# Small loads of the opening moved from SyncE's queue to ScalarE's

## The chip, the cores and the metric

One core of one Trainium2 chip. The metric is device microseconds of one execution; the number given is the median of several. Loads are started ("issued") by an engine's queue: in the kernel before, SyncE issues every load, and ScalarE a single transfer late in the kernel. Both engines' transfers run on the core's 16 DMA engines.

## The reference

Two transformer blocks, one behind the other, on x [256, 2048] in float32.

```python
# block 1
ada = silu(c) @ w_ada + b_ada                      # six rows of 2048: shift, scale, gate, twice
h = rms_norm(x, g_pre_mix) * (1 + scale_m) + shift_m
z = h @ w_in                                       # latent attention and gated linear attention
o = concat([mla(z, positions, ...), gla(z, ...)]) @ w_out
x = x + gate_m * rms_norm(o, g_post_mix)
h = rms_norm(x, g_pre_ffn) * (1 + scale_f) + shift_f
x = x + gate_f * rms_norm((silu(h @ w_gate) * (h @ w_up)) @ w_down, g_post_ffn)
# block 2
z = rms_norm(x, ln_mix_pre_2) @ w_in_2             # sparse attention with a relative bias, pooling
x = x + rms_norm(merge(nsa(z, rel_bias_2), pool(z)) @ w_mix_out_2, ln_mix_post_2)
mem_n = rms_norm(mem_2, ln_mem_2)
x = x + rms_norm(cross_attention(rms_norm(x, ln_x_pre_2), mem_n @ w_xkv_2) @ w_xo_2, ln_x_post_2)
x = x + rms_norm(ffn(rms_norm(x, ln_ffn_pre_2)), ln_ffn_post_2)
```

The positions enter through the rotary angles alone; the gains, `c` and `b_ada` are vectors of 256 to 12288 elements.

## The kernel before

The order of work on every engine is written out by hand; each engine runs its own list in order, and semaphores join them.

Weights come in slabs of 1 MB (128 partitions by 2048 floats) into `raw`, a ring of four slots. SyncE issues a slab with `slab()` (line 465) and waits, from the fifth on, until the slot's last slab is done (`slab_done`, counted up by VectorE). A slab is split for full precision: ScalarE copies it rounded into `wh` (`hi()`, line 696), VectorE writes the rest into `wl` (`lo()`, line 2278), and TensorE multiplies three times (lines 1461 to 1463). Slabs of `w_ada` are not multiplied on TensorE: VectorE weighs them by silu(c) and adds them up (`ada_part`, lines 2471 and 2479).

The opening, by engine:

- SyncE, through `load()` (line 475): the constants `CON` (532 KB, with the identity matrix and the rotary frequencies), the positions, the memory `MEM` (2 MB, rows of 8 KB), ten vectors into rows of one tile `VROW`, the bias `b_ada` into `BROW`, `rel_bias` and `onehot`, then the input `X` (2 MB, rows of 8 KB). Then slabs without a wait: 0 to 3 are parts of `w_ada` (512 rows of 2 KB each), slab 4 is of `w_xkv` and is the first that waits.
- ScalarE: waits for the vectors, makes `cT` = silu(c), writes the high parts `MTh` of the turned memory, takes the squares of X, writes the normed rows `XN`, then slab 4's `wh`.
- TensorE: waits for `con_in` and all eleven of `vec_in`, transposes `VROW` and `BROW` (lines 1518, 1519), then waits for `rel_bias_in` and transposes and multiplies the bias tables (lines 1522, 1524), then turns the memory (line 1416) and the input.
- VectorE: waits for `con_in` and `pos_in`, then computes the rotary angles in a dozen small operations, each waiting for the one before (lines 2439 to 2452), then copies the transposed vectors into `vT`, `bT` and `rbT` (lines 2456, 2458), then the relative bias row (2460), the low parts `MTl` of the memory (2363), and the slabs of `w_ada`.

So the angles stand ahead of `vT` in VectorE's list:

```python
dve.wait_ge(S("con_in"), 16)
dve.wait_ge(S("pos_in"), 16)
link(dve.tensor_copy(posf[:, :], posi[:, :]))
...
for k in range(2):
    dve.wait_ge(S("vec_turned"), k + 1)
    n = (126, 96)[k]
    dve.tensor_copy((vT, bT)[k][:, 0:n], PB[k][:, 0:n]).then_inc(S("vec_out"), 1)
```

The relative bias row is written to memory much later by ScalarE's only transfer (line 1029).

Of the kernel before, what the change touches and what calls it, by code (L numbers as in the profile page):

```python
# [22 lines left out]
P = 128  # L23
# [221 lines left out]
def build(nc, A, out):  # L245
    ctx = ExitStack()
    with ctx:
        named = {}

        def S(name):  # L250
            if name not in named:
                named[name] = ctx.enter_context(nc.semaphore(name))
            return named[name]
# [3 lines left out]
        def sb(name, shape, dt=F32):  # L257
            t = nc.alloc_sbuf_tensor_at(name, shape, dt, offset=base[0])
            base[0] += -(-4 * int(np.prod(shape[1:])) // 32) * 32
            return t  # L260

        def at(name, shape, offset, dt=F32):
            return nc.alloc_sbuf_tensor_at(name, shape, dt, offset=offset)
# [32 lines left out]
        posi = sb("posi", [P, RB], I32)  # L296
# [22 lines left out]
        VROW = at("VROW", [P, P], zb + 4 * 12928)  # L319
        BROW = at("BROW", [P, P], zb + 4 * 13056)  # L320
# [64 lines left out]
        onehot = at("onehot", [BUCKETS, SEQ], zb + 4 * 11264)  # L385
        rb16 = at("rb16", [NH, BUCKETS], zb + 4 * 11520)
# [64 lines left out]
        def _(sp):  # L451
# [22 lines left out]
            def load(name, dst, src, **how):  # L474
                sp.dma_start(dst, src, **how).then_inc(S(name), 16)

            load("con_in", CON[:, :], A["const"])
            load("pos_in", posi[:, :], A["positions"].rearrange("(r p) -> p r", p=P), allow_slow_non_contiguous=True)
            load("mem_in", MEM[:, :, :], A["mem_2"].rearrange("(r p) n -> p r n", p=P))
            at_row = 0  # L480
            for name, n in (("g_pre_mix", 16), ("g_pre_ffn", 16), ("ln_mix_pre_2", 16), ("ln_x_pre_2", 16),
                            ("ln_mem_2", 16), ("ln_ffn_pre_2", 16), ("c", 16), ("g_q", 4), ("g_kv", 2),
                            ("pool_scale_2", 8)):
                load("vec_in", VROW[at_row:at_row + n, :], A[name].rearrange("(t p) -> t p", p=P))
                at_row += n
            load("vec_in", BROW[0:96, :], A["b_ada"].rearrange("(t p) -> t p", p=P))
            load("rel_bias_in", rb16[:, :], A["rel_bias_2"])
            load("rel_bias_in", onehot[:, :], A["onehot"])
            load("x_in", X[:, :, :], A["x"].rearrange("(r p) n -> p r n", p=P))

            def ada_part(v, q, s):
# [193 lines left out]
        def _(act):  # L685
# [13 lines left out]
            def skip(n=1):  # L699
                for _ in range(n):  # L700
                    st.next(False)

            def root_table():

                act.activation(rooted[:, :], eps[:, :], ACT.Sqrt)
# [74 lines left out]
            norm_stats("x", lambda r: X[:, r, :], D)  # L780
            norm_rows("x", lambda r: X[:, r, :], lambda r: XN[:, r, :])
            skip(4)
            hi()
            for b in range(TURN_N["x"]):
# [18 lines left out]
            def z_evac(c, done):  # L803
# [3 lines left out]
                for r in range(RB):  # L807
                    act.activation(Z[:, r, c0:c0 + width], PB[z_banks(c)[r]][:, 0:width], ACT.Silu if c0 >= Z_RG else ACT.Copy)\
                        .then_inc(chunk_out, 1)

            skip(4)
            for q in range(4):
                hi()
                h_hi(q)
                for c in range(ZK):
                    if q < 3:
                        skip(len(AHEAD[c]))
                    if q == 3 and c == 2:
                        z_evac(0, st.lin - 1)
                    hi(4 * ZCH[c][1])  # L820
                    if q == 1 and c == 1:
                        act.wait_ge(S("rooted_inv"), NORMS.index("mem") + 1)
                        act.wait_ge(slab_used, 7)
                        for r in range(RB):
                            act.activation(TMP[:, r, :], PB[6 + r][:, :], ACT.Copy, scale=mem_scale(r)).then_inc(chunk_out, 1)
                if q < 3:
                    skip()
                    hi()
                    skip(2)
                if q == 1:  # L830
                    for b in range(2):
                        act.wait_ge(S("xk_turned"), b + 1)
                        f(xkT[:, 2 * b:2 * b + 2, :].rearrange("p h n -> p (h n)"), PB[6 + b][:, :], ACT.Copy, "xk_out")
# [411 lines left out]
            for m in range(STEPS):  # L1245
# [18 lines left out]
                if m == STEP_Q[-1]:  # L1264
                    act.wait_ge(S("nq_turned"), 4)
                    for k in range(4):
                        for a in range(2):
                            par = k % 2
                            dst = Z2[HD * par:HD * par + HD, k // 2, 0:NH * HD].rearrange("p (m a c) -> p a m c", m=2, a=2)[:, a, :, :]
# [2011 lines left out]
```

## Time and profile before

| | |
|---|---|
| median of 3 runs | 2636.43 us (2634.54 to 2641.06) |
| the profiled execution's own time | 2637.83 us |
| its span | 2636.0 us |
| PE (TensorE matmul) busy | 2554.2 us, 97% |
| DVE (VectorE) busy | 2048.3 us, 78% |
| ACT (ScalarE) busy | 1286.6 us, 49% |
| mean DMA rate | 216 GB/s |

The profile is of one execution, times are in us from the span's start. PE's busy time is close to the span, so the kernel as a whole is set by TensorE; the opening, where PE does not work yet, adds its length to it. "Idle before" in a timeline row is how long the engine stood still and what released it. The row of a DMA issue shows how long the issuing engine was occupied with it, not how long the data took.

### The profile page before, as it was taken

Reading aid. Unit: us, or ns where it says so; the run is one execution under the profiler, and the core shown is the slowest. Engines: PE = TensorE matmul, PEld = TensorE weight load, DVE = VectorE, ACT = ScalarE, POOL = GpSimd, SP = SyncE. Lnnn points to the kernel's source line nnn. Section 1 sums busy time; section 2 is a strip of 40 time slices with the busy share of each in tenths; the row PEclk is TensorE's granted clock in tenths of the full one; section 3 lists DMA queues with packets and bytes.
Section 4 is the critical chain, followed back from the end, with each engine's and each line's share of the span. In section 5 each row is a group of like instructions: output and inputs, shape, how many; then the busy total and the mean of one; then the engine's idle time right before and its main releaser. Section 6 shows DMA issues by size and latency. Waiting matters only on the chain.

```text
span 2636.0 us, 32160 instructions
## 1 busy us (share of the span) xinstructions
PE 2554.2 (97%) x12009; PEld 2113.2 (80%) x12009; DVE 2048.3 (78%) x2173; ACT 1286.6 (49%) x1442; POOL 0.2 (0%) x4
## 2 busy tenths in 40 slices
PE   5999999899999999999999999999999999999998
PEld 4788778788887888887998888887888888888886
DVE  7878788888888888887446666565688888888886
ACT  5235464454444445444445545444655555455554
POOL 0000000000000000000000000000000000000000
PEclk8999999999999999999999999999999999999999
DMA  9979879977776656654854444555455666566563
GB/s 331 364 274 327 323 272 342 237 280 255 248 251 211 198 191 193 200 197 142 241 169 151 146 149 156 174 194 175 160 174 194 195 200 194 191 197 200 191 194 142
DMA packets 268176, 568.24 MB, mean 216 GB/s; under 512 B 9890, under 2 KB 46624, under 8 KB 258737
## 3 DMA queue, kind: packets, MB, share of 16 engines
q1 hardware_dynamic: 266018, 563.83, 63.7%
q10 hardware_dynamic: 2064, 3.15, 1.1%
q8 instruction: 62, 1.02, 0.2%
q14 instruction: 32, 0.25, 0.0%
HBM read 561.69 MB, written 5.24 MB: 215 GB/s over the span
## 4 chain that ended last, share of the span: by engine, by line
PE 81%; DVE 6%; ACT 2%; issue 2%; DMA 1%; DVEq 0%; ACTq 0%
PE bank L1461 15%; PE bank L1463 15%; PE bank L1462 15%; PE bank L1867 9%; PE bank L1869 9%; PE bank L1868 9%; DVE wl L2278 3%; DVE TB L2278 1%; DMA raw<-in_w_ffn_up 1%; ACT wh L696 1%; PE bank L1416 1%; PE bank L2098 1%; PE bank L1835 1%; ACT wh L1096 1%; PE bank L2046 1%
## 5 line engine op out<-in xcount | busy, mean ns | idle before, releaser
L2278 DVE TENSOR_TENSOR wl<-raw,wh 128x2048 fp32r<-128x2048 f32 (+4 forms) x506 | 982.9, 1948 | 387.3 <-ACT wh L696 367.6
L696 ACT ACTIVATE wh<-raw 128x2048 fp32r<-128x2048 f32 (+4 forms) x362 | 678.7, 1875 | 933.8 <-PE bank L1463 679.0
L1461 PE MATMUL bank<-wh,XTh 128*128 128x512 f32 (+4 forms) x1368 | 531.3, 388 | 13.3 <-DVE wl L2278 13.1
L1463 PE MATMUL bank<-wh,XTl 128*128 128x512 f32 (+4 forms) x1368 | 521.7, 381 | 0.0
L1462 PE MATMUL bank<-wl,XTh 128*128 128x512 f32 (+4 forms) x1368 | 520.5, 380 | 0.0
L1867 PE MATMUL bank<-wh,XTh 128*128 128x512 f32 x920 | 363.9, 395 | 5.8 <-DVE wl L2278 4.7
L1869 PE MATMUL bank<-wh,XTl 128*128 128x512 f32 x920 | 358.6, 390 | 0.0
L1868 PE MATMUL bank<-wl,XTh 128*128 128x512 f32 x920 | 358.5, 390 | 0.0
L1461 PEld LDWEIGHTS bank<-wh,XTh 128*128 128x128 f32 x1368 | 259.5, 190 | 62.6 <-issue 15.1
L1463 PEld LDWEIGHTS bank<-wh,XTl 128*128 128x128 f32 x1368 | 258.9, 189 | 43.2
L1462 PEld LDWEIGHTS bank<-wl,XTh 128*128 128x128 f32 x1368 | 259.5, 190 | 40.6 <-issue 0.5
L1461 PE MATMUL bank<-wh,HTh 128*128 128x512 f32 x640 | 249.9, 391 | 0.0
L1463 PE MATMUL bank<-wh,HTl 128*128 128x512 f32 x640 | 249.0, 389 | 0.0
L1462 PE MATMUL bank<-wl,HTh 128*128 128x512 f32 x640 | 249.0, 389 | 0.0
L1867 PEld LDWEIGHTS bank<-wh,XTh 128*128 128x128 f32 x920 | 172.6, 188 | 53.9 <-DVE wl L2278 19.3
L1869 PEld LDWEIGHTS bank<-wh,XTl 128*128 128x128 f32 x920 | 172.7, 188 | 36.6
L1868 PEld LDWEIGHTS bank<-wl,XTh 128*128 128x128 f32 x920 | 172.8, 188 | 33.9
L1096 ACT ACTIVATE wh<-raw 128x1024 fp32r<-128x1024 f32 x144 | 148.3, 1055 | 74.5 <-PE bank L1869 74.5
L1096 ACT ACTIVATE wh<-TB 128x1024 fp32r<-128x1024 f32 x108 | 110.6, 1055 | 138.8 <-PE bank L1869 137.5
L2278 DVE TENSOR_TENSOR ROWB<-ROWB,bank 128x512 f32<-128x512 f32 x176 | 113.0, 684 | 56.7 <-PE bank L1463 54.3
L1461 PEld LDWEIGHTS bank<-wh,HTh 128*128 128x128 f32 x640 | 120.1, 188 | 25.3 <-issue 0.5
L1462 PEld LDWEIGHTS bank<-wl,HTh 128*128 128x128 f32 x640 | 120.1, 188 | 25.3 <-issue 0.5
(364 smaller groups left out, 2921.7 us busy)
## 6 DMA issues: line engine op xcount, KB each, us to landing
raw<-in_w_ada SPq DMA_DIRECT2D x96, 1024.0 KB, 6.1
raw<-in_w_in SPq DMA_DIRECT2D x48, 1024.0 KB, 5.2
raw<-in_w_ffn_gate SPq DMA_DIRECT2D x44, 1024.0 KB, 5.2
raw<-in_w_ffn_up SPq DMA_DIRECT2D x44, 1024.0 KB, 5.2
raw<-in_w_ffn_down SPq DMA_DIRECT2D x44, 1024.0 KB, 5.0
raw<-in_w_gate SPq DMA_DIRECT2D x44, 1024.0 KB, 5.1
raw<-in_w_up SPq DMA_DIRECT2D x44, 1024.0 KB, 5.2
raw<-in_w_down SPq DMA_DIRECT2D x44, 1024.0 KB, 5.0
```

The costliest lines, as they stand in the source:

```text
L696: act.activation(wh[:, st.lin % 2, 0:width], raw[:, st.raw % 4, 0:width], ACT.Copy).then_inc(hi_made, 1)
L1096: ins = act.activation(wh[:, st.lin % 2, 1024 * half:1024 * half + 1024], src, ACT.Copy)
L1416: mm = pe.transpose(PB[turn_bank(name, b)][:, SEQ * k + P * r:SEQ * k + P * r + P], src(r, 2 * b + k), ident)
L1461: pe.matmul(out_, hi_t[:, k, rows], w[0][:, q, :], start=first and q == 0, stop=False)
L1462: pe.matmul(out_, hi_t[:, k, rows], w[1][:, q, :], start=False, stop=False)
L1463: mm = pe.matmul(out_, lo_t[:, k, rows], w[0][:, q, :], start=False, stop=last and q == n - 1)
L1835: mm = pe.transpose(PB[4 + b][:, SEQ * q + P * r:SEQ * q + P * r + P], HROW[:, r, P * (2 * b + q):P * (2 * b + q) + P], ident)
L1867: pe.matmul(PB[bank][:, :], xh(q), w_[0][:, cols], start=first and q == 0, stop=False, skip_group_check=True)
L1868: pe.matmul(PB[bank][:, :], xh(q), w_[1][:, cols], start=False, stop=False, skip_group_check=True)
L1869: mm = pe.matmul(PB[bank][:, :], xl(q), w_[0][:, cols], start=False, stop=True, skip_group_check=True)
L2046: pe.matmul(PB[2 + u % 2][:, 0:2 * nk].rearrange("p (b n) -> p b n", b=2), QT(i, par, r), KT2(g, nk), start=True, stop=True).then_inc(S("n ...
L2278: return dve.tensor_tensor(out_, a, b, op)
```

## The change

Fourteen loads leave SyncE's list and are issued by ScalarE at the start of its own, ahead of all its other work: the ten vectors, `b_ada`, `rel_bias`, `onehot`, and last the positions, which were SyncE's second load. SyncE issues the constants, the memory, the input and the slabs one after another. Nothing else changes; the semaphores and what waits for them are the same.

```diff
--- before.py
+++ after.py
@@ -475,17 +475,7 @@
                 sp.dma_start(dst, src, **how).then_inc(S(name), 16)
 
             load("con_in", CON[:, :], A["const"])
-            load("pos_in", posi[:, :], A["positions"].rearrange("(r p) -> p r", p=P), allow_slow_non_contiguous=True)
             load("mem_in", MEM[:, :, :], A["mem_2"].rearrange("(r p) n -> p r n", p=P))
-            at_row = 0
-            for name, n in (("g_pre_mix", 16), ("g_pre_ffn", 16), ("ln_mix_pre_2", 16), ("ln_x_pre_2", 16),
-                            ("ln_mem_2", 16), ("ln_ffn_pre_2", 16), ("c", 16), ("g_q", 4), ("g_kv", 2),
-                            ("pool_scale_2", 8)):
-                load("vec_in", VROW[at_row:at_row + n, :], A[name].rearrange("(t p) -> t p", p=P))
-                at_row += n
-            load("vec_in", BROW[0:96, :], A["b_ada"].rearrange("(t p) -> t p", p=P))
-            load("rel_bias_in", rb16[:, :], A["rel_bias_2"])
-            load("rel_bias_in", onehot[:, :], A["onehot"])
             load("x_in", X[:, :, :], A["x"].rearrange("(r p) n -> p r n", p=P))
 
             def ada_part(v, q, s):
@@ -699,6 +689,21 @@
             def skip(n=1):
                 for _ in range(n):
                     st.next(False)
+
+            def load(name, dst, src, **how):
+                act.dma_start(dst, src, **how).then_inc(S(name), 16)
+
+
+            at_row = 0
+            for name, n in (("g_pre_mix", 16), ("g_pre_ffn", 16), ("ln_mix_pre_2", 16), ("ln_x_pre_2", 16),
+                            ("ln_mem_2", 16), ("ln_ffn_pre_2", 16), ("c", 16), ("g_q", 4), ("g_kv", 2),
+                            ("pool_scale_2", 8)):
+                load("vec_in", VROW[at_row:at_row + n, :], A[name].rearrange("(t p) -> t p", p=P))
+                at_row += n
+            load("vec_in", BROW[0:96, :], A["b_ada"].rearrange("(t p) -> t p", p=P))
+            load("rel_bias_in", rb16[:, :], A["rel_bias_2"])
+            load("rel_bias_in", onehot[:, :], A["onehot"])
+            load("pos_in", posi[:, :], A["positions"].rearrange("(r p) -> p r", p=P), allow_slow_non_contiguous=True)
 
             def root_table():
```

## Rows read from the trace of the kernel before

**Rows 1.** The page, busy time, share of the span and instructions of each engine.

```profile
PE 2554.2 (97%) x12009; PEld 2113.2 (80%) x12009; DVE 2048.3 (78%) x2173; ACT 1286.6 (49%) x1442; POOL 0.2 (0%) x4
```

**Rows 2.** Windows: us, busy of PE, PEld, DVE, ACT, POOL; PEclk, DMA share, GB/s.

```profile
26.00:30.00 4.00, 0.00 (x0) 0.00 (x0) 3.96 (x8) 3.55 (x5) 0.00 (x0) 0.69 0.80 251
...
36.00:60.00 24.00, 19.49 (x81) 17.01 (x80) 22.17 (x36) 12.40 (x18) 0.00 (x0) 0.71 1.03 373
```

**Rows 3.** Timeline, all engines, 0 to 45 us.

```profile
0.74 0.38 SPq L475 DMA_DIRECT2D CON<-in_const  x1
...
2.16 0.47 SPq L475 DMA_DIRECT2D VROW<-in_g_pre_mix  x1
...
5.66 0.17 DVE L2439 CAST posf<-posi 128x2 f32<-128x2 int32 x1 [4.76 <-DMA posi<-in_positions]
5.85 0.42 SPq L475 DMA_DIRECT2D VROW<-in_c  x1
...
6.84 0.23 SPq L475 DMA_DIRECT2D VROW<-in_g_kv  x1
...
8.71 0.43 SPq L475 DMA_DIRECT2D X<-in_x  x1
...
9.16 0.23 DVE L2452 TENSOR_SCALAR ang<-ropes 128x128 f32<-128x128 f32 x1
...
14.37 0.45 PE L1518 MATMUL bank<-CON,VROW 126*128 126x126 f32 x1 [14.37 <-DMA BROW<-in_b_ada]
...
14.85 0.29 DVE L2456 COPY vT<-bank 128x126 f32<-128x126 f32 x1 [5.46 <-PE bank L1518]
...
18.59 6.43 DVE L2363 SCALAR_TENSOR_TENSOR MTl<-bank,vT,MTh 128x256 fp32r<-128x256 f32 x16 [1.54 <-ACT MTh L689]
...
24.94 0.87 DVE L2471 TENSOR_SCALAR ACC<-raw,cT 128x512 f32<-128x512 f32 x2
...
27.16 0.37 SPq L465 DMA_DIRECT2D raw<-in_w_xkv  x1
...
32.51 1.91 ACT L696 ACTIVATE wh<-raw 128x2048 fp32r<-128x2048 f32 x1 [0.60 <-DMA raw<-in_w_xkv]
...
36.40 2.29 DVE L2278 TENSOR_TENSOR wl<-raw,wh 128x2048 fp32r<-128x2048 f32 x1
```

**Rows 4.** DMA issues, 0 to 60 us: count, KB, us to landing.

```profile
CON<-in_const SPq DMA_DIRECT2D x1, 532.0 KB, 3.5
...
posi<-in_positions SPq DMA_DIRECT2D x1, 1.0 KB, 4.4
```

**Rows 5.** Two issues of SyncE's timeline; packets moved until 10.2, 15.1, 17.9 us.

```profile
10.24 4.85 SPq L465 DMA_DIRECT2D raw<-in_w_ada  x1
15.13 2.79 SPq L465 DMA_DIRECT2D raw<-in_w_ada  x1
...
DMA packets 767, 2.50 MB, mean 245 GB/s; under 512 B 341, under 2 KB 405, under 8 KB 533
...
DMA packets 1305, 4.20 MB, mean 278 GB/s; under 512 B 495, under 2 KB 749, under 8 KB 877
...
DMA packets 1616, 5.32 MB, mean 297 GB/s; under 512 B 508, under 2 KB 762, under 8 KB 1105
```

**Rows 6.** DMA queues, 4:5, 5:9 us; ScalarE's only issue; queues 491.1:491.9 us.

```profile
DMA packets 102, 0.05 MB, mean 50 GB/s; under 512 B 96, under 2 KB 96, under 8 KB 96
...
q1 hardware_dynamic: 102, 0.05, 46.2%
...
q1 hardware_dynamic: 189, 1.41, 89.4%
...
489.70 0.67 ACTq L1029 DMA_DIRECT2D rel_scratch<-relrow  x1
...
q10 hardware_dynamic: 55, 0.08, 70.0%
q1 hardware_dynamic: 44, 0.07, 23.3%
```

## Prediction

> **What bounds the kernel now.** I read the page first: TensorE is busy for 97% of the span [rows 1], so over the whole kernel only PE's time counts, and a load matters only where PE or what feeds it stands still. The change touches nothing but the start, so I went to the timeline of the first 40 us [rows 3]. The reader is to follow one chain there. PE does nothing until 14.37 us, when the last of the small vectors lands. VectorE copies the transposed vectors out at 14.85, TensorE turns the memory, and from 18.59 VectorE works almost without a pause: the low parts of the memory until 25.0, then the first adaLN slabs from 24.94, the first `lo()` at 36.40. VectorE is what sets the pace, since slabs 4 and up are issued only when it has released a slot: slab 4 goes out at 27.16, where slab 0 is finished. The DMA engines show the same: 0.80 busy in 26 to 30 us, where slots are missing, and 1.03 in 36 to 60 [rows 2]. Every later event hangs on this chain, none on the clock of the launch. So the price of the change is the shift of one event, the copy of `vT` at 14.85 us, carried unshortened to the end.
>
> Two things must be there before that copy. One is the vector loads and their transposes (14.37 plus 0.5). The other is hidden today: VectorE is in order, and ahead of the copy stands the rope arithmetic, which begins when the positions land (5.66) and ends at 9.16 + 0.23 = 9.39, so it takes 3.73 us [rows 3]. It has 14.85 - 9.39 = 5.46 us of slack. Positions in use later than 5.66 + 5.46 = 11.1 us move everything.
>
> **The change, part by part.** *SyncE.* Fourteen issues leave the queue: the positions, ten vectors, the bias row, two tables. The input goes out right behind the memory, at about 1.7 us instead of 8.71, and slabs 0 to 3 follow. This gains nothing on the chain. The memory is needed after the vectors. Slab 0 is first read at 24.94, long after its slot in a queue that moves 0.40 MB per us, and VectorE comes to it from other work without a wait. The one place where ScalarE waits for an early slab is 0.60 us at 32.51 for slab 4, and VectorE's `lo()` for it starts at 36.40 directly after other work, so even that is covered [rows 3]. Cover lost would need these loads more than 10 us later, and they get earlier.
>
> *ScalarE.* It has nothing to do before the vectors are out, so the issuing itself is free. Issuing thirteen loads took SyncE 8.71 - 2.16 = 6.55 us, 0.5 each [rows 3]. The positions are now the fourteenth: issued at about 0.74 + 6.55 = 7.3 us instead of 1.18, if nothing holds the issues up. They landed 4.4 us after their issue; the constants 3.5 us [rows 4].
>
> *What may hold the issues up.* SyncE's issue of slab 2 began at 10.24 and lasted 4.85 us, that of slab 3 lasted 2.79, against some 0.4 for others, and neither waits for a semaphore [rows 5]. I counted what was outstanding. CON is 128 rows, the positions 256 elements, MEM and X 256 rows each, the small loads 270 rows, a slab 512 rows, and each transfer has a closing packet on each engine it uses, 16 for a large one. Issued through slab 2: 2988 packets, of which 1305 had moved when its issue returned; through slab 3: 3516, of which 1616 had moved. That leaves 1683 and 1900, or 105 and 119 per DMA engine. When slab 1 went in unheld, 106 were left. So an issue stands while a hundred-odd packets per engine are outstanding. After the change CON, MEM, X and slabs 0 and 1 are 1744 packets, 109 per engine, all issued by some 3.1 us; slab 2 then stands. Slab 3's issue returns when 2800 - 1900 = 900 packets have moved, at the earliest count: CON, MEM and X (688, 4.74 MB) and 212 rows of 2 KB, together 5.2 MB; by the other count, 1683, 5.6 MB. CON's 0.54 MB are in by 4.2 us; the rest at (5.32 - 4.20) MB in 2.8 us, 0.40 MB per us [rows 5], takes to 15.8 or 16.9 us.
>
> *If ScalarE's issues stand with SyncE's.* No row shows an issue from ScalarE while SyncE's stands; the only one in the run falls outside [rows 6]. It put in 3 MB, 129 packets per engine, in 0.67 us, more than SyncE's queue held when it was stopped, so a plain limit per queue is not all there is. I take blocking as a little likelier than not. ScalarE then gets five issues out by 3.1 us and one between slabs 2 and 3. Eight are left at 15.8, from `c` to the positions; on SyncE the seven ahead took 8.71 - 5.85 = 2.86 us. Positions issued 18.7, landed 3.5 us later at 22.2, rope begun 22.2 + 0.1, ended 26.0, copy of `vT` at 26.05: **11.2 us later**. Bounds: with issues of 0.23 us, as the shortest row has, and ScalarE getting in twice more, 9; with 16.9 us and a landing of 4.4, 13.
>
> The Trainium skill, "Perfetto Trace Analysis", section "DMA Instruction — HWDGE (DVE, Sync)", says that one descriptor generator is locked for exclusive use by one sequencer until all its descriptors are made, and that the profiled issue holds both the wait for the lock and the generation. By that rule a stalled slab issue stands in ScalarE's way and the sum is the 11.2 us; without it, the 3.5 us of the next part. This trace agrees so far as the held issues go; on the lock between two engines no run here speaks yet.
>
> **The rivals.** *The queues are independent, not slower (the other side).* The positions are issued at 7.3 us. At best they land 4.4 us later, 11.7, in use 0.6 us past the slack: +0.7. At worst they alternate with the rows of X. In rows 6 the two queues moved 55 and 44 packets side by side, about one for one. In 4 to 5 us 102 packets took 46.2% of 16 us, 7.4 us; six of 8 KB at 0.33 leave 0.06 us for a small one; in 5 to 9 us 172 rows of 8 KB and 17 small ones took 57.2 us, 0.33 us each. The busiest engine gets 49 packets from ScalarE's queue, closing ones counted, 17 of them the positions'. Six fit before MEM starts at 4.2; until X is through at 14.7 (4.2 MB at 0.40) 27 turns of 0.39 us go by; the last 16 beside rows of 2 KB (0.08 + 0.06) end at 16.9: copy at 20.8, +6. I take +3.5, the middle: 2639.9 us. It decides where the positions are in use before 19.0 us, 7.9 us (0.3%) past the slack. For it speaks that ScalarE's transfer was being served 1.4 us after its issue at 489.70, with SyncE's packets in the same engines [rows 6].
>
> *The earlier loads pay, or the positions are not late.* With all ScalarE issues as short as the 0.23 us of `g_kv`, at a step of 0.25, the positions go out at 4.0 and land at 8.4, the copy comes at 12.2: -2.6 us, 2633.8. Against it: only the loads of few rows were that short. A gain of 0.3% would need the copy at 6.9 us, and the rope work alone ends later than that even behind positions landed at 5.66.
>
> *The shift is lost or grows further on.* DMA is full from 36 us on and PE's clock moves between its levels; a start in another phase could change a few us either way. No row makes that likely; it is in the range.
>
> **How the numbers follow.** The profiled execution took 2637.83 us (span 2636.0), the median of the runs is 2636.43; the shift is added to the median: 2636.4 + 11.2 = 2647.6 us. Chances: blocking 0.52, independent 0.40, positions not late 0.05, something else 0.03. Blocking alone gives 2645 to 2650; the range takes in the independent case down to +1: 2637 to 2650. 0.3% is 7.9 us, about what a measurement here can tell from no change. Of the blocking case a fifth falls under it (more turns for ScalarE, an earlier release), so slower 0.43; same 0.54, from the independent case, the not-late case and that fifth; faster 0.03. The classes and the point differ because the blocking case lies just above the bound.
>
> **What would show it.** In the profile after, ScalarE's issues: some of several us, side by side with SyncE's slab 2 and 3, mean blocking; an even row of 0.4 us each means independence. The wait of `posf` for the positions: until about 22 us, 12 to 17 us, or under 11. The rope arithmetic must end directly at the copy of `vT`; if the copy waits for PE instead, the vectors were later than the positions and my choice of the last load is wrong. The distance from that copy to slab 4's issue (14.85 to 27.16, 12.3 us) should stay. The prediction fails if this distance changes, if SyncE's issues are not held with 109 packets per engine outstanding, or if ScalarE's go through beside them.

## The result: slower by 0.23%, inside the forecast range, by another mechanism

| | median, us | runs | lowest to highest |
|---|---|---|---|
| before | 2639.12 | 9 | 2634.54 to 2643.05 |
| after | 2646.18 | 9 | 2639.82 to 2647.87 |

The ratio is 1.0023, 95% interval 1.0015 to 1.0031: about 6 us more. It is below the 0.3% that the prediction called slower, and clear of no change by its interval. The forecast time was 2647.6, from a shift of 11.2 us. Two single executions far from all others, one of `rows_2k` (9015.5 us) and one of `small_first` (3185.27 us), are left out of the ratios below.

The page of the changed kernel shows nothing of this in its totals; PE is as busy as in [rows 1].

```profile
PE 2555.0 (97%) x12009; PEld 2111.5 (80%) x12009; DVE 2047.8 (78%) x2173; ACT 1286.9 (49%) x1442; POOL 0.2 (0%) x4
```

The timeline of its first 45 us, the rows that answer to [rows 3]:

```profile
0.74 0.39 SPq L475 DMA_DIRECT2D CON<-in_const  x1
0.75 0.42 ACTq L694 DMA_DIRECT2D VROW<-in_g_pre_mix  x1
...
1.18 0.43 SPq L475 DMA_DIRECT2D MEM<-in_mem  x1
...
1.66 0.47 SPq L475 DMA_DIRECT2D X<-in_x  x1
...
4.98 0.24 ACTq L694 DMA_DIRECT2D VROW<-in_g_kv  x1
...
6.86 0.46 ACTq L694 DMA_DIRECT2D posi<-in_positions  x1
...
13.95 0.44 PE L1523 MATMUL bank<-CON,VROW 126*128 126x126 f32 x1 [13.95 <-DMA BROW<-in_b_ada]
...
17.67 0.17 DVE L2444 CAST posf<-posi 128x2 f32<-128x2 int32 x1 [16.77 <-DMA posi<-in_positions]
...
21.17 0.23 DVE L2457 TENSOR_SCALAR ang<-ropes 128x128 f32<-128x128 f32 x1
21.31 0.28 DVE L2461 COPY vT<-bank 128x126 f32<-128x126 f32 x1
...
22.84 6.45 PE L1421 MATMUL bank<-CON,MEM 128*128 128x128 f32 x32
...
25.04 6.54 DVE L2368 SCALAR_TENSOR_TENSOR MTl<-bank,vT,MTh 128x256 fp32r<-128x256 f32 x16 [1.54 <-ACT MTh L679]
...
33.72 0.37 SPq L465 DMA_DIRECT2D raw<-in_w_xkv  x1
```

Read it along the chain. The bias row, the last vector, is in at 13.95 us, 0.4 earlier than before. The positions come into use at 17.67 instead of 5.66. The rope work follows, and the copy of `vT` starts at 21.31, directly behind it: its row has no idle time, where before it had 5.46 us. The shift is 21.31 - 14.85 = 6.46 us, and slab 4 is issued at 33.72 instead of 27.16, 6.56 us later. The distance between the two, 12.3 us before, is 12.4.

SyncE's two held issues of slabs (a held issue is one that occupies its engine for several us), the answer to [rows 5] (its timeline, two windows):

```profile
3.35 7.55 SPq L465 DMA_DIRECT2D raw<-in_w_ada  x1
...
10.94 3.28 SPq L465 DMA_DIRECT2D raw<-in_w_ada  x1
```

And ScalarE's issues in the middle of the first of these:

```profile
3.35 0.52 ACTq L694 DMA_DIRECT2D VROW<-in_ln_ffn_pre  x1
3.90 0.44 ACTq L694 DMA_DIRECT2D VROW<-in_c  x1
4.37 0.58 ACTq L694 DMA_DIRECT2D VROW<-in_g_q  x1
```

SyncE's issue of slab 2 stood for 7.55 us, and ScalarE's went on beside it, nine of them from 3.35 us on, at 0.24 to 0.58 us each. The positions were issued at 6.86 us, before SyncE's came free at 10.90. So ScalarE's issues were not blocked. Just before, with both engines issuing, `ln_mem_2` took 0.61 and slab 1 0.59 us, against some 0.4; that they slow each other is not shown, since SyncE alone took 0.63 for the same `ln_mem_2` in the kernel before.

The time went into the queues. Packets, MB and share of the 16 DMA engines' time of SyncE's queue (q1) and ScalarE's (q10) at 4 to 6, 6 to 9, 12 to 13.9 and 13.9 to 15.5 us, the answer to [rows 6]:

```profile
q1 hardware_dynamic: 93, 0.75, 93.1%
q10 hardware_dynamic: 41, 0.01, 2.3%
...
q1 hardware_dynamic: 159, 1.21, 95.7%
q10 hardware_dynamic: 145, 0.04, 5.5%
...
q1 hardware_dynamic: 86, 0.70, 94.8%
q10 hardware_dynamic: 88, 0.03, 7.4%
...
q1 hardware_dynamic: 219, 0.51, 87.2%
q10 hardware_dynamic: 212, 0.00, 8.6%
```

The transfers, with KB and us from issue to landing, the answer to [rows 4]:

```profile
MEM<-in_mem SPq DMA_DIRECT2D x1, 2048.0 KB, 8.7
X<-in_x SPq DMA_DIRECT2D x1, 2048.0 KB, 13.6
...
posi<-in_positions ACTq DMA_DIRECT2D x1, 1.0 KB, 10.7
```

From 6 us on the two queues move packets one for one: 159 and 145, 86 and 88, 219 and 212. From 4 to 6 us, with several of ScalarE's loads issued already, it is only 41 beside 93; why is not known. While SyncE's are rows of 8 KB, 88 small packets take 1.9 us; beside rows of 2 KB, 212 take 1.6. The positions need 10.7 us from issue to landing, where SyncE's second load took 4.4.

The time of one execution is noisier than the opening. The one profiled here took 2641.36 us, only 3.5 more than that of before, though it is 6.6 us late at slab 4. The gate weights were issued 6.6 us later than in the trace of before (119.8 and 113.2), the gain of `ln_x_post_2` 6.5 (1858.5 and 1852.0), that of `ln_ffn_post_2` 4.9 (2598.9 and 2594.0). The medians show the whole shift, and this trace lost part of it on its last 800 us; its time lies at the low end of the nine. So a single trace is good for the opening, and its later points wander by some us.

### The profile page after: what moved, and what is told of

Same layout as the page of the kernel before. It is cut to its first block, busy times and chain, and to the rows that moved or that the text cites. A ratio compares the mean times of both kernels' runs of the same rounds, so it can differ in the third digit from the quotient of the medians.

```text
span 2639.6 us, 32160 instructions
## 1 busy us (share of the span) xinstructions
PE 2555.0 (97%) x12009; PEld 2111.5 (80%) x12009; DVE 2047.8 (78%) x2173; ACT 1286.9 (49%) x1442; POOL 0.2 (0%) x4
## 4 chain that ended last, share of the span: by engine, by line
PE 81%; DVE 6%; ACT 2%; issue 2%; DMA 1%; DVEq 0%; ACTq 0%
PE bank L1466 15%; PE bank L1468 15%; PE bank L1467 15%; PE bank L1872 9%; PE bank L1874 9%; PE bank L1873 9%; DVE wl L2283 3%; DVE TB L2283 1%; ACT wh L686 1%; DMA raw<-in_w_ffn_up 1%; PE bank L1421 1%; PE bank L2103 1%; PE bank L1840 1%; ACT wh L1101 1%; PE bank L2051 1%
## 5 line engine op out<-in xcount | busy, mean ns | idle before, releaser
L1466 PE MATMUL bank<-wh,XTh 128*128 128x512 f32 (+4 forms) x1368 | 530.6, 388 | 11.4 <-DVE wl L2283 10.9
```

The lines of the kernel that those rows point to most:

```text
L1466: pe.matmul(out_, hi_t[:, k, rows], w[0][:, q, :], start=first and q == 0, stop=False)
```

## The experiments

The theory that I made after the result, called turns: on each DMA engine the two queues alternate packet by packet, so a small packet of ScalarE's waits for one long row of SyncE's; the positions are last there and the rope work stands behind them. The kernels below, `small_first` with a second set of runs, are told by the start of the memory's turning (16.39 us before, 22.84 after), the issue of slab 4 (27.16, 33.72), and the ratio to the kernel before, which was measured again with each group of kernels. A total said to be so many us above or below is worked out from these ratios.

| kernel | positions in use | memory turned | slab 4 against before | ratio, 95% interval |
|---|---|---|---|---|
| after | 17.67 | 22.84 | +6.6 | 1.0023 (1.0015 to 1.0031) |
| pos_sp | 5.48 | 18.28 | +1.8 | 1.0009 (1.0000 to 1.0018) |
| pos_first_act | 5.98 | 18.36 | +1.9 | 1.0013 (1.0004 to 1.0022) |
| rows_2k | 13.87 | 19.04 | +2.6 | 1.0013 (1.0003 to 1.0022) |
| x_behind | 13.78 | 18.95 | +2.5 | 1.0004 (0.9994 to 1.0013) |
| before_pos_late | 12.14 | 17.31 | +0.9 | 1.0000 (0.9991 to 1.0009) |
| small_first | 4.96 | 11.98 | -4.3 | 0.9994 (0.9985 to 1.0003) |
| small_first_2 | 4.93 | 11.87 | -4.6 | 0.9986 (0.9977 to 0.9995) |

An interval is about 2.4 us to either side, so the traces tell these kernels apart where the ratios can't.

**pos_sp.** The changed kernel with the positions back as SyncE's second load.

```diff
             load("con_in", CON[:, :], A["const"])
+            load("pos_in", posi[:, :], A["positions"].rearrange("(r p) -> p r", p=P), allow_slow_non_contiguous=True)
             load("mem_in", MEM[:, :, :], A["mem_2"].rearrange("(r p) n -> p r n", p=P))
...
-            load("pos_in", posi[:, :], A["positions"].rearrange("(r p) -> p r", p=P), allow_slow_non_contiguous=True)
```

> The changed kernel with one load put back: the positions are SyncE's second load again, the thirteen others stay on ScalarE. Theory (turns): on each DMA engine the two queues alternate packet by packet, so ScalarE's small packets each wait for a row of 8 KB of the memory or the input; the positions, last in that queue, arrive so late that the rope arithmetic ends after the vectors. With the positions early again the copy of vT follows the vectors: at 14.4 us instead of 21.3, and the memory is turned from about 16.9 us (22.8 in the changed kernel, 16.4 before). Total within 1 us of the kernel before, 6 to 7 us below the changed one. Rival (the moved vectors themselves cost the time, because ScalarE's queue or the earlier input and slabs delay them): most of the 6.5 us stays.

Its timeline:

```profile
3.81 2.07 ACTq L695 DMA_DIRECT2D VROW<-in_c  x1
...
5.48 0.17 DVE L2444 CAST posf<-posi 128x2 f32<-128x2 int32 x1 [4.57 <-DMA posi<-in_positions]
...
15.32 0.44 PE L1523 MATMUL bank<-CON,VROW 126*128 126x126 f32 x1 [15.32 <-DMA BROW<-in_b_ada]
...
15.80 0.29 DVE L2461 COPY vT<-bank 128x126 f32<-128x126 f32 x1 [6.60 <-PE bank L1523]
...
18.28 6.14 PE L1421 MATMUL bank<-CON,MEM 128*128 128x128 f32 x32
```

The copy of `vT` again waits for PE (6.60 us) and not for the rope work, and 4.7 of the 6.6 us at slab 4 are gone. The rest was not forecast: the bias row is in use at 15.32, not 13.95, and the memory is turned at 18.28, not 16.9. So the moved vectors cost 1.8 us of their own here. Two things can make this up, and they are not told apart. The vectors take turns with rows of 8 KB (96 packets beside 95 from 12 to 14 us). And ScalarE's issue of `c` stood for 2.07 us, where it took 0.44 in the changed kernel, so `b_ada` was issued at 7.20 instead of 5.55. The changed kernel had its bias row at 13.95 and its one-hot table at 15.53 (14.90 before), and there the rope work hid both. The total missed too: 2.4 us above the kernel before, with an interval from 0 to 4.7, where I had asked for 1 at most, and 3.7 below the changed one instead of 6 to 7.

**pos_first_act.** The fourteen loads stay on ScalarE, the positions first instead of last.

```diff
+            load("pos_in", posi[:, :], A["positions"].rearrange("(r p) -> p r", p=P), allow_slow_non_contiguous=True)
             at_row = 0
...
             load("rel_bias_in", onehot[:, :], A["onehot"])
-            load("pos_in", posi[:, :], A["positions"].rearrange("(r p) -> p r", p=P), allow_slow_non_contiguous=True)
```

> The changed kernel with the positions as the first of ScalarE's fourteen loads instead of the last. Theory (turns): the queue needs the same number of turns in all, so it is empty at the same time, near 17 us; what changes is that 3.7 us of rope work no longer stand behind the last one. Positions in use by about 6 us, the vectors a little later than in the changed kernel: bias row 14.5 to 15.5, one-hot table 16.5 to 17.5, memory turned from about 18 us. Total 4 to 5 us below the changed kernel, 1 to 2 above the one before. Rival (a transfer of 256 single elements is slow wherever ScalarE issues it): the positions take 10 us from issue to use again and the copy comes near 15 us, with the bias row unchanged at 13.95.

```profile
5.98 0.17 DVE L2444 CAST posf<-posi 128x2 f32<-128x2 int32 x1 [5.07 <-DMA posi<-in_positions]
...
16.02 0.44 PE L1523 MATMUL bank<-CON,VROW 126*128 126x126 f32 x1 [16.02 <-DMA BROW<-in_b_ada]
...
16.50 0.29 DVE L2461 COPY vT<-bank 128x126 f32<-128x126 f32 x1 [6.80 <-PE bank L1523]
...
18.36 6.14 PE L1421 MATMUL bank<-CON,MEM 128*128 128x128 f32 x32
```

The same transfer on the same queue is in use at 5.98 us, so it is not slow by itself. Its packets now stand ahead of the vectors, and the bias row comes at 16.02 instead of 13.95. That is what turns forecast, 0.5 us past its range; the memory is turned at 18.36, as forecast near 18. The rival falls. The total is 3.4 us above the kernel before and 2.6 below the changed one, where I had asked for 1 to 2 and 4 to 5; with intervals of 2.4 us to either side that does not speak against the 4.7 us of the trace at slab 4. One part of this is not turns: with the positions early, the memory lands at 11.6 us (1.18 and 10.4 to landing) and not at 9.9 as in the changed kernel. `before_pos_late` below comes back to this.

**rows_2k.** The same bytes in shorter rows (the input likewise, and the waits for 64 instead of 16).

```diff
-            load("mem_in", MEM[:, :, :], A["mem_2"].rearrange("(r p) n -> p r n", p=P))
+            for q in range(4):
+                load("mem_in", MEM[:, :, 512 * q:512 * q + 512], A["mem_2"].rearrange("(r p) n -> p r n", p=P)[:, :, 512 * q:512 * q + 512])
```

> The changed kernel with the memory and the input each loaded in four pieces of 512 columns, so that SyncE's packets are rows of 2 KB (0.08 us) instead of 8 KB (0.33 us); bytes and ScalarE's list stay the same. Theory (turns): a turn of ScalarE's queue costs 0.14 us instead of 0.39, the queue empties nearly as it is issued, the positions are in use at 11 to 12.5 us instead of 17.7 and the copy of vT comes at 15 to 16.3. Total 5 to 6 us below the changed kernel. Rival (the DMA engines are full of bytes, and the positions come when the bytes ahead of them have moved): in use near 17.7 again, no change.

```profile
11.60 0.44 PE L1525 MATMUL bank<-CON,VROW 126*128 126x126 f32 x1 [11.60 <-DMA BROW<-in_b_ada]
...
13.87 0.17 DVE L2446 CAST posf<-posi 128x2 f32<-128x2 int32 x1 [12.96 <-DMA posi<-in_positions]
...
17.51 0.28 DVE L2463 COPY vT<-bank 128x126 f32<-128x126 f32 x1
...
19.04 6.14 PE L1423 MATMUL bank<-CON,MEM 128*128 128x128 f32 x32
```

The rival, that the bytes ahead decide, asked for 17.7 and falls: with the same bytes the bias row is in use 2.4 us and the positions 3.8 us earlier. The size was missed: 13.87, not 11 to 12.5, and the copy at 17.51, not 15 to 16.3; the total is 2.6 us below the changed kernel instead of 5 to 6. Beside rows of 2 KB ScalarE's queue got one for one in no stretch of this trace: 55 packets beside 401 (4 to 7 us), 224 beside 571 (7 to 10), 240 beside 344 (10 to 12), 156 beside 377 (12 to 14). What held it to five packets per engine and us in the last I did not find out. So the row's length counts, but one for one is not shown for this kernel; the trace does not tell on which engines ScalarE's queue had work all this time.

**x_behind.** The same bytes and the same rows in another order: the input behind slabs 0 to 3.

```diff
-            load("x_in", X[:, :, :], A["x"].rearrange("(r p) n -> p r n", p=P))
...
             for v in range(2):
                 for s in range(4):
                     ada_part(v, 0, s)
                 if v == 0:
+                    load("x_in", X[:, :, :], A["x"].rearrange("(r p) n -> p r n", p=P))
                     xkv(0)
```

> The changed kernel with SyncE's order alone changed: constants, memory, slabs 0 to 3, then the input, so that ScalarE's small packets stand beside rows of 8 KB only until about 10 us and beside rows of 2 KB after. Theory (turns): positions in use at 12.5 to 14.5 us instead of 17.7, memory turned from 18 to 19.5 instead of 22.8; the input lands near 24, before ScalarE comes to it; total 3 to 4.5 us below the changed kernel. Rival (what counts is that everything is issued early, in whatever rows): positions in use near 17.7 again.

```profile
11.04 0.44 PE L1523 MATMUL bank<-CON,VROW 126*128 126x126 f32 x1 [11.04 <-DMA BROW<-in_b_ada]
...
13.78 0.17 DVE L2444 CAST posf<-posi 128x2 f32<-128x2 int32 x1 [12.87 <-DMA posi<-in_positions]
...
17.42 0.28 DVE L2461 COPY vT<-bank 128x126 f32<-128x126 f32 x1
...
18.95 5.36 PE L1421 MATMUL bank<-CON,MEM 128*128 128x128 f32 x28
```

As turns has it: 13.78 and 18.95 us, by order alone. The input landed at 26.3 us, later than the forecast 24 and about when ScalarE first used it, at 26.34 without a wait. The total is 5 us below the changed kernel by the ratios, a little more than the forecast 3 to 4.5, and 1 above the kernel before, within its interval of no change.

**before_pos_late.** The kernel before, one queue, with the positions moved behind the one-hot table.

```diff
-            load("pos_in", posi[:, :], A["positions"].rearrange("(r p) -> p r", p=P), allow_slow_non_contiguous=True)
...
             load("rel_bias_in", onehot[:, :], A["onehot"])
+            load("pos_in", posi[:, :], A["positions"].rearrange("(r p) -> p r", p=P), allow_slow_non_contiguous=True)
             load("x_in", X[:, :, :], A["x"].rearrange("(r p) n -> p r n", p=P))
```

> The kernel before with a single edit: the positions are SyncE's last small load, behind the one-hot table and ahead of the input; ScalarE issues nothing. Theory (only the place of the positions ahead of the rope work matters, whichever engine issues them): they are issued at 8.3 us and land with the tables, in use near 15, rope work until 18.8, copy of vT 4 us later than before, slab 4 issued 4 us later, total 3 to 4.5 us above the kernel before. Rival (the loss of the changed kernel comes from the second queue): the total stays within 1 us of the kernel before.

```profile
11.65 0.44 PE L1518 MATMUL bank<-CON,VROW 126*128 126x126 f32 x1 [11.65 <-DMA BROW<-in_b_ada]
...
12.14 0.17 DVE L2439 CAST posf<-posi 128x2 f32<-128x2 int32 x1 [11.23 <-DMA posi<-in_positions]
...
15.78 0.28 DVE L2456 COPY vT<-bank 128x126 f32<-128x126 f32 x1
...
17.31 6.14 PE L1416 MATMUL bank<-CON,MEM 128*128 128x128 f32 x32
```

Here my theory missed and the rival's number held. I had asked for 4 us, it is 0.9 at slab 4 and nothing in the ratio. Last in SyncE's queue the positions are in use at 12.14 us, not near 15. The reason stands in its first row: the bias row is in at 11.65 instead of 14.37. The memory landed 8.4 us after an issue at 1.18, at 9.6, where before it took 10.9 after 1.65, until 12.5. Half a microsecond of this is the earlier issue; what else no longer lies ahead of it are the positions' own 272 packets: in the trace of before the DMA engines moved 50 GB/s in 4 to 5 us [rows 6]. `pos_first_act` agrees from the other queue, with the memory 1.7 us later when the positions are early. How so few bytes hold the memory up is not shown. So the second place was dear too, by nearly 3 us, hidden from me because the vectors paid for it. Being last costs little in the one queue; being last in ScalarE's, beside rows of 8 KB, puts slab 4 at 33.72 us instead of 28.01. The second queue alone is not the whole cause: `x_behind` has it as well, and its slab 4 is issued at 29.68.

**small_first.** All small loads ahead of the big ones, on both queues.

```diff
             load("con_in", CON[:, :], A["const"])
+            load("pos_in", posi[:, :], A["positions"].rearrange("(r p) -> p r", p=P), allow_slow_non_contiguous=True)
+            at_row = 0
+            for name, n in (("g_pre_mix", 16), ("g_pre_ffn", 16), ("ln_mix_pre_2", 16), ("ln_x_pre_2", 16),
+                            ("ln_mem_2", 16)):
+                load("vec_in", VROW[at_row:at_row + n, :], A[name].rearrange("(t p) -> t p", p=P))
+                at_row += n
             load("mem_in", MEM[:, :, :], A["mem_2"].rearrange("(r p) n -> p r n", p=P))
...
-            at_row = 0
-            for name, n in (("g_pre_mix", 16), ("g_pre_ffn", 16), ("ln_mix_pre_2", 16), ("ln_x_pre_2", 16),
-                            ("ln_mem_2", 16), ("ln_ffn_pre_2", 16), ("c", 16), ("g_q", 4), ("g_kv", 2),
+            at_row = 80
+            for name, n in (("ln_ffn_pre_2", 16), ("c", 16), ("g_q", 4), ("g_kv", 2),
...
-            load("pos_in", posi[:, :], A["positions"].rearrange("(r p) -> p r", p=P), allow_slow_non_contiguous=True)
```

> All small loads ahead of the big ones on both queues: SyncE issues the constants, the positions and five vectors, then the memory, the input and the slabs; ScalarE issues the five other vectors, the bias row, rel_bias and the one-hot table. Theory (turns): nothing with long rows is in the engines while the small packets are, so all of them have landed by 7 us and the positions by 5.7; the rope work ends at 9.4 and the copy of vT comes there; the memory, issued at 4.0, has landed by 11 and is turned from 11 to 11.5 us, 5 us earlier than in the kernel before. Total 5 us below the kernel before (0.2%). Rival (the start is set by the bytes of the memory and of the slabs): the memory or slab 0 comes too late and less than 2 us are left.

Its timeline, and under it two windows (us, PE, PEld, DVE, ACT, POOL, PEclk, DMA share, GB/s):

```profile
4.96 0.17 DVE L2448 CAST posf<-posi 128x2 f32<-128x2 int32 x1 [4.05 <-DMA posi<-in_positions]
...
6.79 0.44 PE L1527 MATMUL bank<-CON,VROW 126*128 126x126 f32 x1 [6.79 <-DMA VROW<-in_ln_mem]
...
8.60 0.28 DVE L2465 COPY vT<-bank 128x126 f32<-128x126 f32 x1
...
11.98 6.51 PE L1425 MATMUL bank<-CON,MEM 128*128 128x128 f32 x32 [1.79 <-DMA MEM<-in_mem]
...
22.86 0.37 SPq L465 DMA_DIRECT2D raw<-in_w_xkv  x1
...
30.50 1.91 ACT L692 ACTIVATE wh<-raw 128x2048 fp32r<-128x2048 f32 x1 [2.90 <-DMA raw<-in_w_xkv]
```

```profile
20.00:30.00 10.00, 2.30 (x11) 2.33 (x12) 9.96 (x17) 7.18 (x7) 0.00 (x0) 0.56 1.05 387
...
36.00:60.00 24.00, 20.05 (x81) 16.95 (x81) 20.96 (x35) 12.37 (x15) 0.00 (x0) 0.79 1.01 363
```

The vectors are in use at 6.79 and the copy of `vT` starts at 8.60, 6.3 us earlier than before. Now the memory is what PE waits for (1.79 us), and its turning starts at 11.98, 4.4 us earlier and 0.5 past the forecast. The total is 1.6 us below the kernel before, with an interval that takes in no change, and not the 5 of the forecast; the rival had less than 2 us left, and this set does not rule it out. A second set was run.

> The kernel of small_first once more, for a narrower interval against the kernel before. In its profile the memory was turned 4.4 us earlier than before, and slab 4 issued 4.3 us earlier, but the loads of the gate weights, a hundred microseconds on, only 2.3 us earlier. Theory (from there on the DMA engines set the pace, so that an earlier start is worth only the time in which they stood idle before): 1 to 3 us below the kernel before. Rival (the 2.3 us was one execution's chance, and the 4.3 us are carried on): 4 us below.

The two traces agree at 110.9 and 110.0 us for the gate weights, 2.3 and 3.2 earlier than before, out of 4.3 and 4.6 at slab 4. The reason given for the loss, that the DMA engines set the pace from there, fits some rows: they are at 1.05 of their time from 20 to 30 us and at 1.01 from 36 to 60, and ScalarE waits 2.90 us for slab 4 where it waited 0.60 [rows 3]. It is not shown, and two numbers speak against it. The total of the second set is 3.7 us below the kernel before (interval 1.3 to 6.1), outside the 1 to 3 of the theory and next to the 4 of its rival. And later in the same two traces the lead is back: the gain of `ln_x_post_2` is issued 5.9 and 3.9 us earlier than before (1846.1 and 1848.1 against 1852.0), that of `ln_ffn_post_2` 5.4 and 5.1. Such late points wander (in `before_pos_late`, 0.9 us late at slab 4, `ln_x_post_2` is 5.3 late), so neither side is settled. The second set is faster than the kernel before, 0.14% with an interval clear of 1; the first, with its interval just over 1, points the same way. Against the changed kernel it is 0.3 to 0.4% by the two ratios, not measured side by side; it has the lowest ratios of this study.

## Why the number was right and its reason was not

- *The chain.* Right. The opening is set by the copy of `vT`, the rope work ahead of it takes 3.73 us (17.67 to 21.40), it had 5.46 us of slack, and the shift is carried on: 6.46 us at the copy, 6.56 at slab 4, about 6 in the ratio. That nothing is lost or gained behind slab 4 rests on the ratio, since the later points of a trace wander. `pos_sp` takes the rope work out of the chain and 4.7 of the 6.6 us go with it.
- *ScalarE's issues.* Right as to the step when nothing holds them up: the positions at 6.86 us, forecast 7.3. SyncE's slab 2 was held as forecast, slab 3's issue returned at 14.22, forecast 15.8.
- *Blocking.* This is the step that failed: the prediction had ScalarE's last eight issues stand until SyncE's issue of slab 3 returned, so that the positions went out at 18.7 us, and gave this a chance of 0.52. They went out at 6.86, beside an issue of SyncE held for 7.55 us, and by its own last sentence the prediction fails here. No row had shown the blocking, and I took it as likelier than not. The Trainium skill, "Perfetto Trace Analysis", section "DMA Instruction — HWDGE (DVE, Sync)", has the generator locked for exclusive use while it makes an instruction's descriptors. In this trace nine of ScalarE's issues went through in 0.24 to 0.58 us each while SyncE's stood, so that rule does not carry over to a held issue, and the measurement decides. A shorter hold-up between the two is not excluded: in `pos_sp` one ScalarE issue stood for 2.07 us at the start of SyncE's held one of 9.36. But SyncE alone took 1.08 for one of these loads in the kernel before, so what makes such an issue long stays open.
- *Independent queues.* This is what happened, half a microsecond above its upper bound. The positions landed at 17.6 us where the upper sum had 16.9, the copy came at 21.31 against 20.8, +6.46 against +6. The mis-sized term is the value taken between the ends: +3.5, the middle, though I had written that the input lies in the way. Counting turns, 49 packets on the busiest engine, was the better method, and its result should have been the value. That it came so close is luck in part, since two of its terms were off against each other: a small packet took 0.03 us (7.4% of 30.4 us for 88) and not 0.06, and in 4 to 6 us ScalarE's queue got 41 turns beside 93 and not one for one. The Trainium skill, "DMA: Bandwidth & Descriptors", section "Queues, rings and completion order", says that a DMA engine goes round its queues packet by packet. The trace of the changed kernel agrees from 6 us on, with a row of 8 KB as one packet; that of `rows_2k`, 55 to 240 packets beside 344 to 571, does not show it one for one.
- *The closeness of 2647.6 to 2646.18* is chance in good part: the medians lie 7.1 us apart and not 11.2, and 2.7 us come from another median of the kernel before (2639.12, taken with the nine runs, instead of 2636.43). By the ratio the shift was 6 us, about half of the 11.2.
- *Not seen at all:* that the positions' place in the kernel before cost nearly 3 us there (`before_pos_late`), and that the vectors, moved to ScalarE with the positions left in place, cost 1.8 (`pos_sp`).

## What to carry to other kernels

Do not count on a second issuing queue to bring small loads past large ones: here each small packet waited for about one packet of the other queue. An estimate of the price is the number of packets on the busiest DMA engine times the time of the other queue's row, 0.33 us for 8 KB here; with the 0.08 us of 2 KB rows it came out too low (`rows_2k`: 13.87 us against 12.5 at most). Put what is needed first ahead of the long rows in time, not beside them (`small_first`). A load of many tiny elements held up what stood behind it, so it belongs last if what waits for it has slack; both at once, small loads first and the positions last among them, was not run. Look at what stands behind the last load in the in-order list of the engine that uses it: here 3.73 us of work that nobody needed yet.

## What the runs showed of the hardware that was not expected

- Nine of ScalarE's DMA issues took 0.24 to 0.58 us each while SyncE's issue of a slab stood for 7.55 us. In `pos_sp` one issue of ScalarE's took 2.07 us beside one of SyncE's of 9.36.
- From 6 us on, two queues with work on the same DMA engines moved packets one for one in the changed kernel (SyncE's to ScalarE's 159 to 145, 86 to 88, 219 to 212), with sizes from 4 bytes to 8 KB. From 4 to 6 us it was 93 to 41, and in `rows_2k`, with all of SyncE's rows at 2 KB from 4.5 us on, 344 to 240 at the evenest.
- With a transfer of 1 KB in 256 elements ahead of it in the same queue, the memory landed at 12.5 us instead of 9.6, of which 0.5 is its later issue; with it early in the other queue (`pos_first_act`), at 11.6 instead of 9.9.
